# The last gate projection as three 16-bit products, its two weight blocks split and stored in the short sequence's queries

## The chip, the cores and the metric

The kernel runs on one core of a Trainium2 chip. The engines of a core work side by side, each through its own list of instructions in order: TensorE (PE, with its weight loads PEld), VectorE (DVE), ScalarE (ACT), GpSimd (POOL) and SyncE (SP), which here only issues transfers. They wait for each other at semaphores. The metric is the device time of one execution in microseconds (us).

## The reference

One layer of an encoder over two request groups with shared weights: a long sequence A of 512 tokens (four tiles of 128) and a short one B of 256 (two tiles), width 1024. A combined input projection feeds differential attention and a bidirectional mLSTM; their outputs go through `w_out`; then PEER picks 16 of 16384 experts for each of 8 heads and token. The change is in the part after that:

```
x = x + peer(rms_norm(x, norm_ffn), peer_wq, peer_subkeys, peer_u, peer_v)
gate = sigmoid(rms_norm(x, norm_ple) @ ple_w_gate)
x = x + (p[i] @ ple_w_proj) * gate
y = rms_norm(x, norm_final)
```

`ple_w_gate` is 1024x1024, `p[i]` has 256 columns. All inputs and outputs are f32.

## The kernel before, in words

The order of work is written out by hand for each engine. Sequence B goes first through its projections, mixing, attention, output projection and queries; then sequence A does the same, with B's expert search and row gathers (the rows of `peer_u`) as background work on VectorE. After that two long stages go over all 128 blocks of experts for A, "up" and "down", with gathered rows of `peer_v` for B as background; then come the gates and the last norm.

**Weight blocks.** A weight block is 1024x512. For B, each of its 13 blocks (`PER_SEQ`; 7 of `w_in`, 2 of `w_out`, 4 of `peer_wq`) is loaded raw in two halves (`load_raw`, L536, three raw buffers), and split into two 16-bit parts: ScalarE casts each half to a high part (`cast_w`, L1175), VectorE subtracts it from the raw value for the low part (`split_w`, L1554). A product of two f32 matrices is then three 16-bit products, high x high, high x low, low x high (`contract3`, L809). The split block is also stored to scratch memory `scr_w` (`store_block`, L541), and sequence A loads it from there already split (`load_block`, L547). There are two buffers `Ws` for split blocks. SP issues these transfers in the order of its list, and before A's first block it waits for all of B's stores (`w_stored`). The semaphore `w_split` counts split halves; `load_raw` and `store_block` wait for it.

**Queries of B** (`queries`). For each of 16 heads TensorE forms a query with `contract3` (L809), ScalarE copies it (L1333), TensorE scores it against the keys (L1012), ScalarE takes the scores (`take_scores`, L1320), and POOL writes them to memory (L717). `take_scores` has two buffers: it waits until the write two heads before has landed. ScalarE's casts of blocks 11 and 12 stand behind the fourth and eighth head; blocks and heads are counted from 0 where they have a number.

**Start of A.** TensorE forms the gate rows (`gate_rows`), VectorE copies them out of PSUM (L1577) into memory that lies over x rows of A (the mixer reads no x; SP loads these rows again later), and TensorE starts the projections (`project`), which wait for the first block. VectorE convolves what they give (L1589, L1591).

**The end.** The norm before the gates is done for A ("pleA", four tiles) and B ("pleB", two tiles). ScalarE squares (L1146), VectorE scales (L1532), TensorE transposes each tile in two halves into two PSUM banks (L785), ScalarE copies each half as f32 into `hT_all` (`norm_copies`, L1182), which frees the bank. Then for each of two column blocks and each tile a gate group: 8 f32 products with the gate block, 2 f32 products `p @ ple_w_proj` (`contract`, L791; one f32 product is two instructions in the trace). That makes 8 groups for pleA and 4 for pleB. ScalarE takes the sigmoid (L1485), VectorE multiplies and adds to x (`gated`, L2005, L2007). A group may start when the sum of the group two before is done. Between the gated sums of pleA VectorE adds the last 31 gathered rows of `peer_v` to B's x (L1870; shares 5, 5, 5, 5, 5, 4, 2), in four row buffers; POOL gathers a row (L727) when its buffer has been used. pleB needs B's x whole, so it starts after the last row. The two gate blocks come straight from `ple_w_gate`, long before, in the down stage.

```
contract(ps[:, 2 + 2 * (g % 2), :], lambda c: hT_all[:, c, t * P:(t + 1) * P], lambda c: W[:, n % 2, c, :])
contract(ps[:, 3 + 2 * (g % 2), :], lambda c: pT[:, c, t * P:(t + 1) * P],
         lambda c: wp[:, c, 512 * i:512 * i + 512], 2).then_inc(pg_done, 1)
```

## Time and profile before

| | |
|---|---|
| median of 3 runs | 2341.34 us (2328.17 to 2342.55) |
| the profiled execution | 2334.71 us, of which the span of the trace 2333.0 us |
| TensorE busy | 2122.9 us (91%) |
| VectorE busy | 1859.0 us (80%) |
| ScalarE busy | 838.9 us (36%) |
| GpSimd busy | 775.6 us (33%) |
| TensorE's granted clock, mean | 0.962 |

The profile is of one execution. Times in it count from the start of the span. Busy shares are means over stages with different limits; the chain that ended last is followed back from the last instruction, at each step to what released it or to the instruction before on its engine. "issue" in the chain is time in which the engine waited for nothing that the profile shows. In a row of the timeline, the bracket at its end is the engine's idle time just before and what ended it. Matmuls overlap, so the mean time of one is longer than its share of the busy time.

### The profile page before, as it was taken

The numbers are of one execution on the slowest core, as the hardware profiler recorded it, in microseconds if no ns is written. First come the engines' busy times: TensorE is split into PE (matmuls) and PEld (weight loads), VectorE is DVE, ScalarE is ACT, GpSimd is POOL, SyncE is SP. The second block draws the span as 40 slices with busy tenths as digits, with TensorE's granted clock in tenths as the row PEclk, the third lists the DMA queues.
The fourth block names the chain that finished last, engine by engine and source line by source line (L and its number), as shares of the span: only waits on it lengthen the run. The fifth ranks groups of instructions, "written<-read, shape, count | busy, mean of one in ns | idle before, by whom it ended". The sixth has DMA issues, their size and how long they took to land.

```text
span 2333.0 us, 28635 instructions
## 1 busy us (share of the span) xinstructions
PE 2122.9 (91%) x10566; PEld 1072.4 (46%) x10744; DVE 1859.0 (80%) x3479; ACT 838.9 (36%) x1244; POOL 775.6 (33%) x617
## 2 busy tenths in 40 slices
PE   6777998988897899899999999689999999999897
PEld 5345743544453354454454454234444444444443
DVE  6764297688678899999999978678888878889473
ACT  6443213244223344444444444222333232323203
POOL 0000101223342033333433455344444545444150
PEclk9888999999898999999999999889999999999998
DMA  8744623554686468888788899999999999999371
GB/s 319 290 166 159 230 92 134 180 191 152 219 326 204 162 248 312 305 284 330 281 287 302 323 369 350 385 393 388 389 388 386 377 363 347 376 391 383 113 243 55
DMA packets 234492, 652.78 MB, mean 280 GB/s; under 512 B 19056, under 2 KB 84976, under 8 KB 219760
## 3 DMA queue, kind: packets, MB, share of 16 engines
q1 hardware_dynamic: 136976, 302.76, 36.1%
q0 software_dynamic: 75776, 274.76, 32.5%
q10 hardware_dynamic: 21600, 73.41, 8.0%
q8 instruction: 86, 1.41, 0.2%
q14 instruction: 54, 0.44, 0.1%
HBM read 547.05 MB, written 103.81 MB: 279 GB/s over the span
## 4 chain that ended last, share of the span: by engine, by line
DVE 45%; PE 24%; DMA 19%; issue 4%; ACT 3%; POOL 3%; SPq 2%; DVEq 0%; ACTq 0%; POOLq 0%
DMA arena<-peer_v,pk 12%; PE ps L809 8%; DVE arena L1855 8%; PE ps L1106 8%; DVE arena L1749 5%; DMA arena<-peer_u,pk 4%; DVE arena L1870 4%; DVE arena L1947 3%; DVE arena L1942 3%; POOL arena L727 3%; PE ps L1062 3%; PE ps L791 2%; DVE arena L1979 2%; DVE pk L1777 2%; DVE pk L1774 2%
## 5 line engine op out<-in xcount | busy, mean ns | idle before, releaser
L1062 PE MATMUL ps<-arena 128*128 128x512 bf16 x2998 | 675.1, 384 | 31.0 <-DVE arena L1749 22.0
L1106 PE MATMUL ps<-arena 128*128 128x512 bf16 x3010 | 663.3, 380 | 28.0 <-DVE arena L1974 24.6
L727 POOL DMA_INDIRECT arena<-peer_u,pk x256 | 372.2, 1454 | 597.7 <-DVE pk L1855 555.4
L727 POOL DMA_INDIRECT arena<-peer_v,pk x256 | 355.7, 1389 | 427.4 <-DVE arena L1870 402.6
L1106 PEld LDWEIGHTS ps<-arena 128*128 128x128 bf16 x3072 | 300.9, 98 | 390.4 <-issue 25.8
L1062 PEld LDWEIGHTS ps<-arena 128*128 128x128 bf16 x3072 | 300.4, 99 | 383.8 <-DVE arena L1749 29.0
L809 PE MATMUL ps<-arena 128*128 128x512 bf16 (+1 forms) x2118 | 431.5, 358 | 11.3 <-DVE arena L1540 2.8
L1870 DVE SCALAR_TENSOR_TENSOR arena<-arena,pk 128x1024 f32<-128x1024 f32 x256 | 328.1, 1282 | 97.1 <-DMA arena<-peer_v,pk 89.9
L1855 DVE CUSTOM_DVE_ANT_0 arena<-arena 128x1024 f32<-128x1024 f32 x256 | 306.3, 1217 | 74.5 <-DMA arena<-peer_u,pk 73.6
L809 PEld LDWEIGHTS ps<-arena 128*128 128x128 bf16 x2160 | 214.1, 100 | 208.1 <-issue 31.8
L1463 ACT ACTIVATE arena<-arena 128x1024 bf16<-128x1024 f32 x128 | 134.6, 1054 | 440.6 <-DMA arena<-peer_v 294.3
L1425 ACT ACTIVATE arena<-ps 128x512 f32<-128x512 f32 x128 | 76.4, 597 | 319.3 <-PE ps L1062 279.3
L1749 DVE TENSOR_TENSOR arena<-arena 128x1024 bf16<-128x1024 f32 x128 | 156.1, 1220 | 7.7 <-ACT arena L1349 7.5
L1979 DVE TENSOR_TENSOR arena<-arena 128x1024 bf16<-128x1024 f32 x128 | 155.7, 1218 | 0.0
L1349 ACT ACTIVATE arena<-arena 128x1024 bf16<-128x1024 f32 x128 | 135.4, 1059 | 42.3 <-ACT arena L1425 25.2
L1436 ACT ACTIVATE arena<-ps 128x512 f32<-128x512 f32 x128 | 126.0, 1089 | 43.5 <-PE ps L1074 40.6
L791 PE MATMUL ps<-arena 128*128 128x512 f32 (+1 forms) x400 | 126.4, 470 | 1.4 <-ACT arena L1182 1.4
L710 POOL TENSOR_SCALAR_AFFINE_SELECT arena<-arena 128x128 f32<-128x128 f32 x48 | 18.2, 399 | 282.7 <-ACT arena L1229 282.2
L1974 DVE TENSOR_TENSOR arena<-arena 128x512 bf16<-128x512 f32 x128 | 87.4, 684 | 8.9 <-ACT arena L1468 8.9
L791 PEld LDWEIGHTS ps<-arena 128*128 128x128 f32 x400 | 66.4, 195 | 58.5 <-issue 56.4
L1969 DVE TENSOR_TENSOR arena<-arena 128x512 f32<-128x512 f32 x128 | 87.4, 684 | 1.2 <-DMA arena<-scr_gates 1.2
L1468 ACT ACTIVATE arena<-arena 128x512 bf16<-128x512 f32 x128 | 78.9, 616 | 24.2 <-DVE arena L1969 23.5
(182 smaller groups left out, 1708.9 us busy)
## 6 DMA issues: line engine op xcount, KB each, us to landing
arena<-uT SPq DMA_DIRECT2D x128, 512.0 KB, 5.6
arena<-peer_v SPq DMA_DIRECT2D x64, 1024.0 KB, 15.2
scr_gelu<-arena ACTq DMA_DIRECT2D x128, 256.0 KB, 5.3
scr_gates<-arena ACTq DMA_DIRECT2D x16, 2048.0 KB, 12.2
arena<-scr_gelu SPq DMA_DIRECT2D x64, 512.0 KB, 10.6
arena<-scr_gates SPq DMA_DIRECT2D x32, 1024.0 KB, 14.0
scr_w<-arena SPq DMA_DIRECT2D x13, 2048.0 KB, 12.1
arena<-scr_w SPq DMA_DIRECT2D x13, 2048.0 KB, 9.4
```

The lines of the kernel that those rows point to most:

```text
L727: g.indirect_dma_start(out=u_rows[place], out_offset=None, in_=peer_u if r < NS * NSLOT else peer_v, in_offset=bass.IndirectOffsetOnAxis(a ...
L791: mm = nc.tensor.matmul(out, lhs(c), rhs(c), start=(c == 0), stop=(c == n - 1))
L809: mm = nc.tensor.matmul(out, lhs(a, c), rhs(b, c), start=(c == 0 and a + b == 0), stop=(c == DC - 1 and a == 1))
L1062: mm = nc.tensor.matmul(ps[:, n % 2, :], w[n % 4][:, c, :], x[:, c, :], start=(c == 0 and w is uh and x is xh), stop=(c == DC - 1 and w is ...
L1106: mm = nc.tensor.matmul(ps[:, 2 * t + half, :], abf[b][:, pa, k, t * P:(t + 1) * P], vbf[b][:, pv, k, half * 512:half * 512 + 512], start= ...
L1349: a.activation(uh[n % 4], uf[:, n % 4].rearrange("p (c n) -> p c n", c=DC), ACT.Copy).then_inc(uh_done, 1)
L1436: ins = a.activation(gst[p % 2][:, :, at:at + 4].rearrange("p k t -> p t k"), ps[:, 2 + 2 * (u % 2) + b, :].rearrange("p (t k) -> p t k", ...
L1463: a.activation(vbf[b][:, 0, k], vf[b][:, k], ACT.Copy).then_inc(vh_done, 1)
L1749: v.tensor_tensor(ul[n % 4], x, uh[n % 4], ALU.subtract).then_inc(u_split, 1)
L1855: v.tensor_tensor_reduce(x, x, xn[:, i], 1.0, 0.0, ALU.mult, ALU.add, dots[:, i, k:k + 1]).then_inc(row_used, 1)
L1870: v.scalar_tensor_tensor(x, u_rows[place], coef[:, i, k:k + 1], x, ALU.mult, ALU.add).then_inc(row_used, 1)
L1979: v.tensor_tensor(vbf[b][:, 1, k], vf[b][:, k], vbf[b][:, 0, k], ALU.subtract).then_inc(vl_done, 1)
```

## The change

The gate products (pleA, pleB) are formed with `contract3` from 16-bit parts. For this, `ple_w_gate`'s two blocks become blocks 13 and 14 of B: they are loaded raw, cast, split and stored behind block 12, in B's queries. Both use one buffer, `Xs`, over the x rows of A; so the cast of block 14 waits until block 13's store has landed. The casts stand behind the tenth and fourteenth head on ScalarE (h = 9 and 13). SP waits for 15 stores instead of 13 before A's first block, VectorE's copy of A's gate rows, which lies over the same memory, waits for them too, and POOL's `pads` waits for 15 split blocks. In the down stage the two blocks are loaded from `scr_w`. `hT_all` holds two 16-bit parts: ScalarE writes the high part (`norm_halves`), VectorE the low part (`low_parts`), and this subtract, no longer ScalarE's copy, frees the PSUM bank for the next transposes.

```diff
         Ws = [halves(W_AT + b * 4096, 4096, 2, DC, 512) for b in range(2)]
+        Xs = halves(X_AT, 4096, 2, DC, 512)
+        Ws_of = lambda n: Ws[n % 2] if n < PER_SEQ else Xs
...
-        hT_all = view(PRE_AT, DC, TOK)
+        hT_all = halves(PRE_AT, DC * TOK, 2, DC, TOK)
...
-        scr_w = nc.dram_tensor("scr_w", (PER_SEQ, P, DC * 512), F32, kind="Internal").ap()
+        scr_w = nc.dram_tensor("scr_w", (PER_SEQ + 2, P, DC * 512), F32, kind="Internal").ap()
...
+        def raw_source(n):
+            return w_source(n if n < PER_SEQ else n + PER_SEQ)
...
-                sp.dma_start(raw[b % 3], w_source(n).rearrange("(c p) n -> p c n", p=P)[:, 4 * part:4 * part + 4],
+                sp.dma_start(raw[b % 3], raw_source(n).rearrange("(c p) n -> p c n", p=P)[:, 4 * part:4 * part + 4],
...
             def store_block(n):
                 sp.wait_ge(w_split, 2 * (n + 1))
-                sp.dma_start(scr_w[n], W[:, n % 2].rearrange("p c n -> p (c n)")).then_inc(w_stored[n % 2], 16)
+                src = W[:, n % 2].rearrange("p c n -> p (c n)") if n < PER_SEQ else view(X_AT, 4096)
+                sp.dma_start(scr_w[n], src).then_inc(w_stored[n % 2], 16)
 
             def load_block(n):
                 sp.wait_ge(*block_read(n - 2))
-                src = scr_w[n - PER_SEQ].rearrange("p (c n) -> p c n", c=DC) if n < 2 * PER_SEQ else \
-                    w_source(n).rearrange("(c p) n -> p c n", p=P)
+                src = scr_w[n - PER_SEQ].rearrange("p (c n) -> p c n", c=DC)
                 sp.dma_start(W[:, n % 2], src).then_inc(w_ready[n % 2], 16)
...
                     for i in range(2):
-                        sp.wait_ge(w_stored[i], 16 * ((PER_SEQ + 1 - i) // 2))
+                        sp.wait_ge(w_stored[i], 16 * ((PER_SEQ + 3 - i) // 2))
                     for n in range(first, first + NIN + 2):
                         load_block(n)
...
                 if s == "B":
                     load_raw(NIN + 3, 1)
-                    for n in range(NIN + 4, PER_SEQ):
+                    for n in range(NIN + 4, PER_SEQ + 2):
                         load_raw(n, 0)
                         store_block(n - 2)
                         load_raw(n, 1)
-                    store_block(PER_SEQ - 2)
-                    store_block(PER_SEQ - 1)
+                    store_block(PER_SEQ)
+                    store_block(PER_SEQ + 1)
...
-            pool.wait_ge(w_split, 2 * PER_SEQ)
+            pool.wait_ge(w_split, 2 * (PER_SEQ + 2))
             pads("A")
...
                         if g >= 2:
                             pe.wait_ge(pp_used, g - 1)
-                        contract(ps[:, 2 + 2 * (g % 2), :], lambda c: hT_all[:, c, t * P:(t + 1) * P], lambda c: W[:, n % 2, c, :])
+                        contract3(ps[:, 2 + 2 * (g % 2), :], lambda a, c: hT_all[:, a, c, t * P:(t + 1) * P],
+                                  lambda b, c: Ws[n % 2][:, b, c, :])
                         contract(ps[:, 3 + 2 * (g % 2), :], lambda c: pT[:, c, t * P:(t + 1) * P],
                                  lambda c: wp[:, c, 512 * i:512 * i + 512], 2).then_inc(pg_done, 1)
...
-            def norm_halves(k, n, into):
+            def norm_halves(k, n, into, first=0):
                 for i in range(2 * n):
-                    t, half = i // 2, i % 2
+                    t, half = first + i // 2, i % 2
...
             def cast_w(n):
 
-                if n >= 2:
+                if n == PER_SEQ:
+                    act.wait_ge(N["hn"], norms_before("mixA", "hn") + 4)
+                elif n > PER_SEQ:
+                    act.wait_ge(w_stored[PER_SEQ % 2], 16 * (PER_SEQ // 2 + 1))
+                elif n >= 2:
                     act.wait_ge(*block_read(n - 2))
                     act.wait_ge(w_stored[n % 2], 16 * (n // 2))
                 out_proj = NIN <= n < NIN + 2
...
                     else:
-                        ins = a.activation(Ws[n % 2][:, 0, 4 * part:4 * part + 4], raw[b % 3], ACT.Copy)
+                        ins = a.activation(Ws_of(n)[:, 0, 4 * part:4 * part + 4], raw[b % 3], ACT.Copy)
                     ins.then_inc(w_hi, 1)
...
+                    if s == "B" and h in (9, 13):
+                        cast_w(PER_SEQ + h // 12)
...
             norm("pleA", range(4), junk2, ready=(x_done, 1, 1))
-            norm_copies("pleA", 4, hT_all)
+            norm_halves("pleA", 4, hT_all)
             gates_of(0, 7)
             act.wait_ge(row_used, 2 * NS * NSLOT)
             norm("pleB", range(4, NT), junk2)
             gates_of(7, 8)
-            norm_copies("pleB", 2, hT_all, 4)
+            norm_halves("pleB", 2, hT_all, 4)
...
             def low_parts(k, i):
-                into = {"mixB": hT["B"], "mixA": hT["A"], "ffnB": hF["B"], "ffnA": hF["A"]}[k]
+                into = {"mixB": hT["B"], "mixA": hT["A"], "ffnB": hF["B"], "ffnA": hF["A"]}.get(k, hT_all)
+                t = i + (4 if k == "pleB" else 0)
                 for half in range(2):
                     dve.wait_ge(N["hi"], norms_before(k, "hi") + 2 * i + half + 1)
-                    at = (slice(None), slice(4 * half, 4 * half + 4), slice(i * P, (i + 1) * P))
+                    at = (slice(None), slice(4 * half, 4 * half + 4), slice(t * P, (t + 1) * P))
                     v.tensor_tensor(into[:, 1][at], ps[:, half, :].rearrange("p (c n) -> p c n", c=4), into[:, 0][at],
                                     ALU.subtract).then_inc(N["hT"], 1)
...
                     else:
-                        ins = v.tensor_tensor(Ws[n % 2][:, 1, 4 * part:4 * part + 4], raw[b % 3],
-                                              Ws[n % 2][:, 0, 4 * part:4 * part + 4], ALU.subtract)
+                        ins = v.tensor_tensor(Ws_of(n)[:, 1, 4 * part:4 * part + 4], raw[b % 3],
+                                              Ws_of(n)[:, 0, 4 * part:4 * part + 4], ALU.subtract)
                     ins.then_inc(w_split, 1)
...
@@ -1566,12 +1572,19 @@
                         scaled(k, tiles, i - 1, gain, loads, into)
                     if i >= 2 and k == "mixA":
                         low_parts(k, i - 2)
-                if k == "mixA":
+                    if i >= 3 and k == "pleA":
+                        low_parts(k, i - 3)
+                if k in ("pleA", "pleB"):
+                    low_parts(k, len(tiles) - 2)
+                if k in ("mixA", "pleA", "pleB"):
                     low_parts(k, len(tiles) - 1)
 
             def gate_rows(s):
                 q = Q[s]
                 dve.wait_ge(gw_ready, 32)
+                if s == "A":
+                    for i in range(2):
+                        dve.wait_ge(w_stored[i], 16 * ((PER_SEQ + 3 - i) // 2))
...
                 if s == "B":
-                    for n in range(NIN + 3, PER_SEQ):
+                    for n in range(NIN + 3, PER_SEQ + 2):
                         split_w(n)
```

Line numbers of the changed file are a little higher than those of the profile before (L536 is now L541, L541 is L547, L547 is L552, L1175 is L1185, L1320 and L1333 are L1323 and L1336, L1532 is L1537, L1870 is L1883, L2005 is L2018).

On SP, from the raw loads of block 11's second half and block 12's first half to A's loads, the list was as follows (`peer_wq` and `ple_w_gate` are raw halves loaded, `scr_w<-arena` a store, `arena<-scr_w` a load for A):

```order
L536 DMA arena<-peer_wq 128x4x512 [waits w_split] x2
L541 DMA scr_w<-arena 128x4096 [waits w_split]
L536 DMA arena<-peer_wq 128x4x512 [waits w_split]
L541 DMA scr_w<-arena 128x4096 [waits w_split] x2
L547 DMA arena<-scr_w 128x4096 [waits pq_done_B,w_stored1,w_stored0]
L547 DMA arena<-scr_w 128x4096 [waits pq_done_B]
```

and is now:

```order
L541 DMA arena<-peer_wq 128x4x512 [waits w_split] x2
L547 DMA scr_w<-arena 128x4096 [waits w_split]
L541 DMA arena<-peer_wq 128x4x512 [waits w_split]
L541 DMA arena<-ple_w_gate 128x4x512 [waits w_split]
L547 DMA scr_w<-arena 128x4096 [waits w_split]
L541 DMA arena<-ple_w_gate 128x4x512 [waits w_split] x2
L547 DMA scr_w<-arena 128x4096 [waits w_split]
L541 DMA arena<-ple_w_gate 128x4x512 [waits w_split]
L547 DMA scr_w<-arena 128x4096 [waits w_split] x2
L552 DMA arena<-scr_w 128x4096 [waits pq_done_B,w_stored1,w_stored0]
L552 DMA arena<-scr_w 128x4096 [waits pq_done_B]
```

Four raw halves and two stores have come in, all ahead of A's first load.

On ScalarE, from the cast of block 12 (two halves, 128x2048) on, heads 8 and later followed each other:

```order
L1175 ACTIVATE arena<-arena 128x2048 [waits raw_ready0,w_stored0,pq_done_B]
L1175 ACTIVATE arena<-arena 128x2048 [waits raw_ready1]
L1333 ACTIVATE arena<-ps 128x256 [waits ps_done,pq_done_B]
L1320 ACTIVATE arena<-ps 128x256 [waits score_out1_B,ps_done]
L1333 ACTIVATE arena<-ps 128x256 [waits ps_done,pq_done_B]
L1320 ACTIVATE arena<-ps 128x256 [waits score_out0_B,ps_done]
L1333 ACTIVATE arena<-ps 128x256 [waits ps_done,pq_done_B]
L1320 ACTIVATE arena<-ps 128x256 [waits score_out1_B,ps_done]
```

Now two casts stand between them, behind heads 9 and 13, counted from 0 (of the rows in between, those of heads 10 to 12 are left out):

```order
L1336 ACTIVATE arena<-ps 128x256 [waits ps_done,pq_done_B]
L1323 ACTIVATE arena<-ps 128x256 [waits score_out1_B,ps_done]
L1336 ACTIVATE arena<-ps 128x256 [waits ps_done,pq_done_B]
L1323 ACTIVATE arena<-ps 128x256 [waits score_out0_B,ps_done]
L1185 ACTIVATE arena<-arena 128x2048 [waits raw_ready2,norm_hn]
L1185 ACTIVATE arena<-arena 128x2048 [waits raw_ready0]
L1336 ACTIVATE arena<-ps 128x256 [waits ps_done,pq_done_B]
...
L1336 ACTIVATE arena<-ps 128x256 [waits ps_done,pq_done_B]
L1323 ACTIVATE arena<-ps 128x256 [waits score_out0_B,ps_done]
L1185 ACTIVATE arena<-arena 128x2048 [waits raw_ready1,w_stored1]
L1185 ACTIVATE arena<-arena 128x2048 [waits raw_ready2]
L1336 ACTIVATE arena<-ps 128x256 [waits ps_done,pq_done_B]
```

The second pair waits for `w_stored1`, the landing of block 13's store; the copies of heads 14 and 15 stand behind it.

On VectorE, the norm before pleA's gates ended with two scalings, and the first gated sum followed:

```order
L1514 TENSOR_SCALAR small<-small 128x1 [waits norm_ssq]
L1515 RECIPROCAL small<-small 128x1 [waits dve_step]
L1532 SCALAR_TENSOR_TENSOR arena<-arena,small 128x1024 [waits norm_rstd]
L1514 TENSOR_SCALAR small<-small 128x1 [waits norm_ssq]
L1515 RECIPROCAL small<-small 128x1 [waits dve_step]
L1532 SCALAR_TENSOR_TENSOR arena<-arena,small 128x1024 [waits norm_trans,norm_rstd] x2
L2005 TENSOR_TENSOR arena<-ps,arena 128x512 [waits pg_sig]
L2007 TENSOR_TENSOR arena<-arena 128x512 [waits dve_step]
```

Now the low parts come in between; a transposed half waits for the one two before it to be subtracted:

```order
L1519 TENSOR_SCALAR small<-small 128x1 [waits norm_ssq]
L1520 RECIPROCAL small<-small 128x1 [waits dve_step]
L1537 SCALAR_TENSOR_TENSOR arena<-arena,small 128x1024 [waits norm_trans,norm_rstd]
L1546 TENSOR_TENSOR arena<-ps,arena 128x4x128 [waits norm_hi] x2
L1537 SCALAR_TENSOR_TENSOR arena<-arena,small 128x1024 [waits norm_trans,norm_rstd]
L1546 TENSOR_TENSOR arena<-ps,arena 128x4x128 [waits norm_hi] x6
L2018 TENSOR_TENSOR arena<-ps,arena 128x512 [waits pg_sig]
L2020 TENSOR_TENSOR arena<-arena 128x512 [waits dve_step]
```

Eight subtracts have come in, two of them ahead of the fourth scaling; pleB has four more.

## Rows read from the trace of the kernel before

**Rows 1.** The page's chain that ended last: shares of the span by engine.

```profile
DVE 45%; PE 24%; DMA 19%; issue 4%; ACT 3%; POOL 3%; SPq 2%; DVEq 0%; ACTq 0%; POOLq 0%
```

**Rows 2.** That chain by time, the end: start us, us, engine, tile, line.

```profile
2209.05 8.87 PE ps L791 x20
...
2219.90 1.29 DVE arena L1870
...
2221.45 1.93 POOL arena L727
...
2225.08 6.09 DMA arena<-peer_v,pk
...
2276.90 1.29 DVE arena L1870
...
2287.96 34.62 PE ps L791 x80
```

**Rows 3.** Groups of instructions by shape, 2200 to 2333 us.

```profile
L791 PE MATMUL ps<-arena 128*128 128x512 f32 x240 | 103.5, 593 | 1.4 <-ACT arena L1182 1.4
...
L1870 DVE SCALAR_TENSOR_TENSOR arena<-arena,pk 128x1024 f32<-128x1024 f32 x31 | 39.8, 1283 | 11.0 <-DMA arena<-peer_v,pk 9.8
```

**Rows 4.** Timeline, queries of the short sequence: start, us, engine, line [idle before].

```profile
248.12 3.70 ACT L1175 ACTIVATE arena<-arena 128x2048 bf16<-128x2048 f32 x2
...
250.05 4.49 DVE L1554 TENSOR_TENSOR arena<-arena 128x2048 bf16<-128x2048 f32 x2 [8.17 <-ACT arena L1175]
...
252.98 0.39 ACT L1320 ACTIVATE arena<-ps 128x256 f32<-128x256 f32 x1
...
261.18 9.98 SPq L547 DMA_DIRECT2D arena<-scr_w x2
...
271.93 10.54 PE L809 MATMUL ps<-arena,gw 128*36 128x512 bf16 x48
```

**Rows 5.** The chain by time at the start of the long sequence.

```profile
283.53 10.32 PE ps L809 x47
...
294.50 0.50 DVE arena L1589
```

**Rows 6.** Lines 536 (raw loads) and 547 (block loads), 190 to 300 us.

```profile
L536 SPq DMA_DIRECT2D arena<-peer_wq x5: 367/368/378, 202.9 to 239.7; - x5
...
DMA to landing us min/median/max: 5.1/6.8/8.1
...
L547 SPq DMA_DIRECT2D arena<-scr_w x2: 320/320/320, 261.2 to 270.8; - x2
...
DMA to landing us min/median/max: 8.5/8.9/9.4
```

**Rows 7.** Timeline: query heads after a pause and later; copies of finished projections.

```profile
218.52 7.31 PE L809 MATMUL ps<-arena 128*128 128x256 bf16 x48 [1.41 <-DVE arena L1540]
...
226.12 2.78 PE L809 MATMUL ps<-arena 128*128 128x256 bf16 x24
...
293.87 0.60 ACT L1193 ACTIVATE arena<-ps 128x512 f32<-128x512 f32 x1 [4.58 <-PE ps L809]
...
299.05 0.60 ACT L1193 ACTIVATE arena<-ps 128x512 f32<-128x512 f32 x1 [4.58 <-PE ps L809]
```

**Rows 8.** Line 1540, the low parts of the earlier norms: ns min/median/max.

```profile
L1540 DVE TENSOR_TENSOR arena<-ps,arena x24: 679/690/693, 13.6 to 616.6; 128x512 bf16<-128x512 f32 x24
```

**Rows 9.** Timeline, third scaling of the norm before the gates.

```profile
2203.36 1.28 DVE L1532 SCALAR_TENSOR_TENSOR arena<-arena,small 128x1024 f32<-128x1024 f32 x1 [0.48 <-PE ps L785]
```

**Rows 10.** Line 541, the stores of split blocks, 190 to 300 us.

```profile
L541 SPq DMA_DIRECT2D scr_w<-arena x4: 338/422/504, 205.6 to 254.6; - x4
...
DMA to landing us min/median/max: 6.6/11.3/12.9
```

**Rows 11.** Stretches: length, busy of PE, PEld, DVE, ACT, POOL, PEclk, DMA share, GB/s.

```profile
215.00:220.00 5.00, 3.42 (x16) 2.54 (x17) 2.52 (x5) 3.60 (x5) 0.00 (x0) 0.50 0.23 95
```

**Rows 12.** ScalarE's waits, 200 to 285 us: total, times, longest.

```profile
ACT arena L1320 <- DMA scr_scores<-arena: 16.4, 6, 6.9
```

More of the change, by code:

```diff
@@ L1171, in cast_w @@
                         for c in range(4):
[L1172 removed]
+                            ins = a.activation(Ws_of(n)[:, 0, 4 * part + c], raw[b % 3][:, c], ACT.Copy,
                                                scale=again08 if part == 0 else mgain[:, c:c + 1])
                     else:
[L1175 removed]
+                        ins = a.activation(Ws_of(n)[:, 0, 4 * part:4 * part + 4], raw[b % 3], ACT.Copy)
                     ins.then_inc(w_hi, 1)
[L1178 to L1183 removed]
             def take_projection(s, i, grp):
```

7 lines of the change are left out of this document (removed).

## The prediction

> **What bounds the kernel now.** I read the page's header and chain first: the chain that ended last is split between VectorE, TensorE and DMA, so no single engine is the bound and each stage has to be read by itself [rows 1]. The change touches two stages: the query heads of the short sequence (about 205 to 283 us) and the end of the kernel (2200 to 2333 us).
>
> At the end, the chain in order of time tells two different stories. In the last four gate groups ("pleB") the chain is TensorE without a break: 80 matmuls in 34.62 us from 2287.96 [rows 2]. In the first eight groups ("pleA") it is not. After the first group (2209.05 to 2217.9) the chain goes to VectorE's row updates (L1870), from there to GpSimd's gathers, to a gather's landing (6.09 us) and back to a row update, and so on until the last of the 31 updates ends at 2278.2 [rows 2, 3]. Those 31 take 58.3 us, 1.88 us each, though one costs 1.28: four buffers and the round trip of a gather set the pace. TensorE's eight groups end at about the same time, by chance. What starts this row chain is the first gated sum, and that waits for the first gate group.
>
> In the short sequence's queries, the chain is TensorE, with ScalarE and score writes between; after its last head TensorE does the long sequence's gate rows (271.93, 10.54 us), and the long sequence's first projection starts at 283.53 [rows 4, 5]. Its weight block was loaded at 261.18 in some 8.9 us [rows 4, 6], so it lay ready some 13 us early: that is the cover this edge has. Behind it VectorE's convolutions are the chain from 294.5 on [rows 5], and VectorE, in order, has nothing else to do before them. A late first projection therefore moves all that follows by the same time.
>
> **The change part by part.**
>
> *Gate products.* A group was 20 f32 matmul instructions (16 gate, 4 for p @ proj) at 0.43 us: 240 took 103.5 us [rows 3], 8.65 a group [rows 2]. It becomes 24 16-bit matmuls of 128x512 and the same 4. Such 24 take 5.18 us in the long sequence's projection, the distance between two copies of a finished group (293.87 and 299.05) [rows 7]; with 4 x 0.43 that is 6.9 us. TensorE saves 1.74 us a group, 20.8 us over twelve.
>
> *Norms before the gates.* Each half of a tile got one ScalarE copy; now VectorE subtracts as well, 0.69 us [rows 8], and only the subtract gives the PSUM half back to the transposes. VectorE's third scaling starts at 2203.36 [rows 9]. I follow it: scaling done 2204.64, two subtracts 2206.0, tile 1 transposed about 2206.9, fourth scaling 2208.2, two subtracts 2209.6; then tile 2 and tile 3 each need transpose 0.7, copy 0.6, subtract 0.69 in a row, and the second half comes 0.7 behind: 2214.0. The first group starts 5.0 us late, ends 5.0 - 1.74 = 3.3 us late, and so do the 31 row updates, since nothing in their round trip has changed. In pleB two tiles cost about 1.0 us more, and four groups save 4 x 1.74 = 6.9 us. The end: +3.3 + 1.0 - 6.9 = **-2.6 us**. Bounds: -8.6 where the subtracts cost nothing (-1.74 - 6.9), and about 0 where all twelve stand in a row (12 x 0.69 = 8.3).
>
> *Two more blocks in the queries.* Four raw loads, four casts, four subtracts and two stores are new; both blocks use one buffer (the long sequence's x rows), so the cast of block 14 waits until block 13's store has landed, and SP's load of the long sequence's first block waits for all stores. One after another:
> - Block 13's first cast can start when head 8's scores are taken, 253.4; ScalarE's cast of half a block is 1.85, VectorE's subtract 2.25 [rows 4].
> - Its second half is loaded only when half of block 12 is split: 250.05 + 2.25 = 252.3. Raw loads land in 6.8 us in the median: 259.1 [rows 6]. Cast and subtract: 263.2. Stores land in 11.3 us in the median, three of the four with raw loads beside them: 274.5 [rows 10]. The store that stood alone took 6.6: issued at 254.6, it let the load go at 261.18 [rows 4, 10].
> - Two casts and the last subtract of block 14: 5.95, to 280.5. Its store, alone, 6.6: 287.1. The load of the first block, 8.9 to 9.4 [rows 6]: **296.2**, where it started at 283.53: +12.7.
>
> Low and high: the stores at 6.6 and everything else at its shortest gives 291, +7; store 13 at 12.9, store 14 at 11.3, the load at 9.4 gives 303, +19.
>
> Behind the waiting cast on ScalarE stand the copies of heads 14 and 15, so TensorE idles in the last heads, does the gate rows from about 280 to 291, and idles again until 296. That hides the gate rows and VectorE's copies of them (VectorE's new wait for the stores ends at 287, before they are done).
>
> TensorE's clock after such a pause: at 215 to 220, after idle and transposes, the granted clock was 0.50, half of 2.4 GHz, and 48 matmuls took 7.31 us where 24 take 2.78 at full clock [rows 7, 11]. That is 1.75 us more, which I add; without it the term would be 0. The middle: 12.7 + 1.75 = **+14.5** (7 to 21).
>
> *Score writes.* The POOL queue's writes of scores share the DMA engines with 8 MB more of SP's. ScalarE waited six times for them, 16.4 us in all, 6.9 at most [rows 12]; three more heads now fall into the crowded stretch. I count them as hidden behind the wait for block 13's store. The Trainium skill, "DMA: Bandwidth & Descriptors", section "Queues, rings and completion order", says that a DMA engine serves its queues in turn, a packet each; by that rule a write of 128 KB never stands behind a whole weight block, and the term is nothing, as I take it. The trace's 6.9 us speaks against relying on it; what that would cost is the third rival.
>
> *Elsewhere.* The gate blocks come in the middle of the long stages from scratch memory instead of the input, the same 2 MB each, long before they are used, so nothing. POOL's pads wait for two more blocks and are needed only by the convolutions.
>
> The sum on the profiled execution (2334.71): +14.5 - 2.6 = +11.9, 2346.6. That execution is 6.6 below the median of the runs; on the median it would be 2353.2. I forecast **2350 us**, between the two.
>
> **Rivals.**
> 1. *The row chain isn't the bound of pleA.* Then all twelve groups count: -20.8 + 6 = -14.8 at the end, with the middle 2341. For it: TensorE and the rows ended together. Against: the chain runs through the gathers from 2219.9 to 2278.2 [rows 2].
> 2. *The stores are hidden.* If the raw loads and stores land as fast as the shortest, and ScalarE's casts slip in, the first projection starts little later: 2341 - 2.6, about 2339. For it: 13 us of cover. Against: store, cast, store, load stand in a row through one buffer. It decides where the chain above is shorter than about 284.
> 3. *The other side: score writes in the crowd.* If heads 10 to 12 each wait the longest seen, 6.9 instead of 3.06 a head, the second cast moves by 3 x 3.8 = 11.5, and the middle is 26: 2341 + 26 - 2.6 = 2365, and with store 14 also crowded 2370. It decides from a landing of about 7 us on.
> 4. *1 and 2 together*: 2341 - 14.8 = 2326.
>
> **How the numbers follow.** Forecast 0.67, rival 1 0.06, rival 2 0.12, rival 3 0.13, rival 4 0.02. The range takes the forecast's bounds (2341 + 7 - 2.6 less the 6.6 of the two bases: 2339; 2341 + 21 - 2.6: 2360), and reaches to rival 2's edge and into rival 3: 2336 to 2366. About 1% (23 us) is what a measurement can tell from no change. Even all 20.8 us of TensorE's saving would stay inside it, so faster by over 1% has 0.02. Slower by over 1% means above 2365: most of rival 3 and the forecast's far end, 0.13. Within 1%: 0.85.
>
> **What would show it.** Right: in the changed trace the cast of block 14 on ScalarE waits for a store's landing by some 5 us or more around 270; the first load of the long sequence leaves SP around 285 to 290 instead of 261; the first long projection starts around 296. In the end a gate group takes 6.9 us, the first starts some 5 us after where it would have, TensorE waits between the eight groups of pleA, and the last four take 28 us. Wrong: a first projection at 284 (rival 2), eight groups without gaps and rows that follow them faster than 1.88 us each (rival 1), waits of ScalarE for score writes that add up to 30 us or more (rival 3).

## The result, and the profile after

The changed kernel takes 2348.62 us in the median of 13 runs (2344.55 to 2361.95), the kernel before 2337.25 in as many (2325.96 to 2342.55): a ratio of **1.0064**, 95% interval 1.0049 to 1.008. That is 15 us slower by the ratio (the two medians lie 11.4 apart), and within 1%, as forecast (2350, range 2336 to 2366). The profiled execution has a span of 2346.4 us, 13.4 more than before, at a mean granted clock of 0.956 (0.962).

The page's chain that ended last, of the changed kernel, shares by engine:

```profile
PE 46%; DVE 36%; DMA 10%; ACT 3%; issue 3%; POOL 2%; SPq 1%; DVEq 0%; ACTq 0%; POOLq 0%
```

More of it runs through TensorE than in [rows 1], less through DMA. This says little by itself: the chain follows what happened to end last in one execution, over all stages. So I went by the two stages, and asked of each how much later it ends than before.

**The middle.** The changed kernel's chain by time (start us, us, what), from block 13's second cast to the first long projection:

```profile
256.70 1.80 ACT arena L1185
258.52 4.50 DVE arena L1560 x2
263.05 12.82 DMA scr_w<-arena
275.89 1.92 ACT arena L1185
...
277.83 1.83 DVE arena L1560
...
280.04 2.29 DVE arena L1560
...
282.36 6.69 DMA scr_w<-arena
289.06 9.20 DMA arena<-scr_w
298.40 13.30 PE ps L814 x48
```

Cast, subtract, store, cast, subtract, store, load: the row of steps that the prediction wrote down, and nothing else of more than 0.4 us between them. The first long projection starts at 298.40 where it started at 283.53 [rows 5], 14.9 later. Its first group is slow as well: ScalarE's first copy of a finished group came at 293.87 - 5.18 = 288.69 before [rows 7] and comes at 306.54 now, 17.9 later. The changed kernel's stretches there (us: length, PE busy, granted clock, DMA share, GB/s):

```profile
295.00:300.00 5.00, 1.60 (x4) 0.72 1.00 428
300.00:305.00 5.00, 5.00 (x15) 0.60 0.62 259
305.00:310.00 5.00, 5.00 (x24) 1.00 0.00 0
```

**The end.** The changed kernel's timeline of TensorE (start, us, engine, line, operation, tiles, shape, count; in brackets the idle time before and what ended it):

```profile
2211.20 1.94 PE L790 MATMUL ps<-ident,arena 128*128 128x128 f32 x8 [6.88 <-DVE arena L1537]
2215.28 1.94 PE L790 MATMUL ps<-ident,arena 128*128 128x128 f32 x8 [2.14 <-DVE arena L1546]
...
2225.31 7.23 PE L814 MATMUL ps<-arena 128*128 128x512 bf16 x24 [1.42 <-DVE arena L1546]
2232.38 1.88 PE L796 MATMUL ps<-arena 128*128 128x512 f32 x4
2234.10 5.34 PE L814 MATMUL ps<-arena 128*128 128x512 bf16 x24
...
2264.81 5.35 PE L814 MATMUL ps<-arena 128*128 128x512 bf16 x24 [2.45 <-DVE arena L2020]
...
2299.55 1.97 PE L790 MATMUL ps<-ident,arena 128*128 128x128 f32 x8 [7.48 <-DVE arena L1537]
...
2305.53 8.07 PE L814 MATMUL ps<-arena 128*128 128x512 bf16 x24 [1.41 <-DVE arena L1546]
```

The gates start 14.1 us after the first transpose (7.7 before), the first group takes 7.23 + 1.73 us, the later ones 5.2 + 1.7, and in pleA TensorE now waits for gated sums (VectorE, L2020). The same stretch's groups by shape (busy us, mean ns | idle before):

```profile
L814 PE MATMUL ps<-arena 128*128 128x512 bf16 x288 | 70.5, 405 | 10.0 <-DVE arena L2020 7.2 <-DVE arena L1546 2.8
L1883 DVE SCALAR_TENSOR_TENSOR arena<-arena,pk 128x1024 f32<-128x1024 f32 x31 | 39.9, 1288 | 10.5 <-DMA arena<-peer_v,pk 9.5
...
L796 PE MATMUL ps<-arena 128*128 128x512 f32 x48 | 22.6, 592 | 0.0
```

TensorE's gates took 103.5 us [rows 3] and take 70.5 + 22.6 = 93.1. The 31 row updates cost what they did. From the first transpose to the end of the trace it was 131.7 us and is 135.2: **+3.5**. One pair of executions is a thin base for this, so here are all that were profiled: the seven whose end has this form without a further edit (the changed kernel and the runs below) take 134.9 to 136.2 us, the two with the f32 end (before and `middle_only`) 131.7 and 132.5.

**The sum.** The middle is 17.7 us late when A's mixing goes on (the same products there, 391.7 before); the last stage starts 9.9 late (first transpose 2201.31, now 2211.20); the end adds 3.5: 13.4. Some 8 us were given back on the way, of which some 5 are the base's own. TensorE's waits in the down stage (us in total, times, longest) of the kernel before, 1860 to 2040 us, were

```profile
PE ps L1106 <- DVE arena L1974: 4.0, 3, 1.9
```

and the changed kernel has no such row. Is that the change? In 14 profiled executions of 14 kernels the wait stands three times (4.0 before, 4.3 in `a0_first`, 3.9 in `mid_all`, below) and is absent or 0.2 in eleven, with and without the change. From the first to the last product of the down stage these three take 670.0 to 671.3 us, the eleven 664.7 to 666.0: it goes with the execution, not with the kernel, and the execution before carried some 5 us that most do not. The other 2 to 3 us lie before the down stage; the up stage alone takes 771.5 to 777.4 us from execution to execution, with and without the change, so one pair of traces cannot tell them from chance.

### The profile page after: what moved, and what is told of

It is laid out like the page before. It is cut to its first block, busy times and chain, and to the rows that moved or that the text cites. A ratio compares the mean times of both kernels' runs of the same rounds, so it can differ in the third digit from the quotient of the medians.

```text
span 2346.4 us, 29034 instructions
## 1 busy us (share of the span) xinstructions
PE 2124.2 (91%) x10840; PEld 1067.8 (46%) x10840; DVE 1877.8 (80%) x3495; ACT 843.3 (36%) x1248; POOL 763.5 (33%) x617
## 4 chain that ended last, share of the span: by engine, by line
PE 46%; DVE 36%; DMA 10%; ACT 3%; issue 3%; POOL 2%; SPq 1%; DVEq 0%; ACTq 0%; POOLq 0%
PE ps L1111 28%; PE ps L814 9%; DVE arena L1868 6%; DVE arena L1762 4%; DMA arena<-peer_u,pk 4%; PE ps L1067 4%; DVE arena L1960 3%; DVE arena L1955 2%; DVE pk L1790 2%; DVE pk L1787 2%; DVE arena L1604 2%; DVE pk L1789 2%; POOL arena L732 1%; DVE arena L1788 1%; DMA scr_scores<-arena 1%
## 5 line engine op out<-in xcount | busy, mean ns | idle before, releaser
L1111 PE MATMUL ps<-arena 128*128 128x512 bf16 x3072 | 665.1, 380 | 19.3 <-DVE arena L1987 19.3
L814 PE MATMUL ps<-arena 128*128 128x512 bf16 (+1 forms) x2448 | 508.5, 365 | 23.1 <-DVE arena L2020 7.2
L732 POOL DMA_INDIRECT arena<-peer_v,pk x256 | 345.7, 1350 | 436.6 <-DVE arena L1883 410.0
L1111 PEld LDWEIGHTS ps<-arena 128*128 128x128 bf16 x3072 | 301.0, 98 | 383.4 <-issue 22.2
L1067 PEld LDWEIGHTS ps<-arena 128*128 128x128 bf16 x3072 | 300.3, 99 | 384.0 <-DVE arena L1762 29.1
L1883 DVE SCALAR_TENSOR_TENSOR arena<-arena,pk 128x1024 f32<-128x1024 f32 x256 | 328.4, 1283 | 74.4 <-DMA arena<-peer_v,pk 67.3
L814 PEld LDWEIGHTS ps<-arena 128*128 128x128 bf16 x2448 | 243.5, 100 | 267.5 <-issue 51.2
L1560 DVE TENSOR_TENSOR arena<-arena 128x2048 bf16<-128x2048 f32 x26 | 58.5, 2288 | 50.0 <-ACT arena L1185 50.0
L1079 PE MATMUL ps<-arena 128*128 128x128 bf16 x1024 | 70.8, 221 | 16.5 <-DVE arena L1960 16.5
## 6 DMA issues: line engine op xcount, KB each, us to landing
arena<-scr_gates SPq DMA_DIRECT2D x32, 1024.0 KB, 17.9
```

What stands on the lines that cost most here:

```text
L732: g.indirect_dma_start(out=u_rows[place], out_offset=None, in_=peer_u if r < NS * NSLOT else peer_v, in_offset=bass.IndirectOffsetOnAxis(a ...
L814: mm = nc.tensor.matmul(out, lhs(a, c), rhs(b, c), start=(c == 0 and a + b == 0), stop=(c == DC - 1 and a == 1))
L1067: mm = nc.tensor.matmul(ps[:, n % 2, :], w[n % 4][:, c, :], x[:, c, :], start=(c == 0 and w is uh and x is xh), stop=(c == DC - 1 and w is ...
L1111: mm = nc.tensor.matmul(ps[:, 2 * t + half, :], abf[b][:, pa, k, t * P:(t + 1) * P], vbf[b][:, pv, k, half * 512:half * 512 + 512], start= ...
L1883: v.scalar_tensor_tensor(x, u_rows[place], coef[:, i, k:k + 1], x, ALU.mult, ALU.add).then_inc(row_used, 1)
```

## Experiments

**The two halves apart.** `tail_only` has the gates in three products, on two blocks that are split anyway; `middle_only` splits and stores the two blocks, and leaves the gates in f32.

```diff
 # tail_only, against the kernel before: split blocks 11 and 12 stand in for the gate's
-                src = scr_w[n - PER_SEQ].rearrange("p (c n) -> p c n", c=DC) if n < 2 * PER_SEQ else \
-                    w_source(n).rearrange("(c p) n -> p c n", p=P)
+                src = scr_w[n - PER_SEQ if n < 2 * PER_SEQ else n - PER_SEQ - 2].rearrange("p (c n) -> p c n", c=DC)
...
 # middle_only, against the changed kernel
...
-                        contract3(ps[:, 2 + 2 * (g % 2), :], lambda a, c: hT_all[:, a, c, t * P:(t + 1) * P],
-                                  lambda b, c: Ws[n % 2][:, b, c, :])
+                        contract(ps[:, 2 + 2 * (g % 2), :], lambda c: hT_all[:, c, t * P:(t + 1) * P], lambda c: W[:, n % 2, c, :])
...
```

> The end of the change without its work in the short sequence's queries: no blocks 13 and 14, the gate products read two split blocks of peer_wq that lie in scratch memory already (so the gates are not those of ple_w_gate; everything else is computed). The prediction's sum says -2.6 us against the kernel before. The trace after, read by stages, says +3.5 (the gates start 6.4 us late after the norm, the first groups of pleA and pleB run at half clock). The rival of a TensorE bound end says -15. In the trace the first projection of the long sequence should start at 283.5 as before.

> The work in the queries alone: blocks 13 and 14 are loaded, split and stored as in the changed kernel, but the gates are formed in f32 from ple_w_gate as before. If the late load of the long sequence's first block is what the change costs: first projection near 298 (before 283.5), the total +15 to +18 us, and the end as before (gates 8.6 us each, rows paced by gathers). If the score writes were no part of it or the delay were absorbed by later stages: below +10.

Measured: `tail_only` 2333.43 us, ratio 0.9991 (0.9976 to 1.0007); `middle_only` 2347.34, 1.0043 (1.0012 to 1.0075). In the traces the loss of the middle is all in `middle_only` (first copied projection 304.90, +16.2; its end takes 132.5 us) and the longer end in `tail_only` (136.2 us, +4.5). So the middle is the cost. That the end is no gain is what the traces say; the run times alone do not: by its ratio `tail_only` is 2 us below before (5.6 below to 1.6 above), where its trace says 4.5 above. That difference of some 6 us, 0.3%, stays open.

**What bounds pleA.** Five of the 31 row updates are put ahead of the first gated sum, in the changed kernel (`rows_first`) and in the one before (`rows_first_f32`).

```diff
-TAIL_SHARE = (5, 5, 5, 5, 5, 4, 2, 0)
+TAIL_SHARE = (5, 5, 5, 5, 4, 2, 0, 0)
+TAIL_FIRST = 5
...
             norm("pleA", range(4), wbc2, 4, hn2)
+            background(TAIL_EARLY)
```

> The changed kernel, with five of the 31 row updates of peer_v put before the first gated sum instead of behind it (VectorE idles there 9.7 us for the first gate group). If the row chain bounds pleA and its start is what counts: pleA ends 8 to 10 us earlier, the total is 8 to 10 us less than the changed kernel. If TensorE bounds pleA: no more than 2 us. If the rows only delay the first gated sum and with it the groups behind: 0.

> The kernel before with the same five row updates put ahead of the first gated sum. TensorE's eight f32 groups take 68.6 us and end with the rows, so by the row chain theory this gains nothing here, 0 to -1 us: TensorE becomes the bound at once. If rows alone were the bound it would gain 8 to 10 us as well.

Measured: `rows_first` 2339.79, ratio 1.0007 (0.9994 to 1.0021); `rows_first_f32` **2326.87, ratio 0.9958 (0.9939 to 0.9976)**, a version faster than both kernels. Counted from the first of the last transposes, in us, out of the timelines:

| | first gated sum | last row ends | pleB's transposes | pleB's gates | end |
|---|---|---|---|---|---|
| before | 17.3 | 76.9 | 82.1 | 86.7 | 131.7 |
| changed | 23.7 | 83.1 | 88.4 | 94.3 | 135.2 |
| `rows_first` | 23.4 | 74.9 | 80.2 | 85.7 | 125.5 |
| `rows_first_f32` | 18.3 | 69.6 | 77.6 | 80.8 | 125.8 |

With the same products, the order of the rows alone takes 9.7 us off the changed kernel's end and 5.9 off that of before. So the row chain, with pleB's norm behind it, is the bound of pleA in both. With the rows out of the way the two forms of the products end at the same place (125.5 and 125.8), and the f32 form is bound by TensorE, whose transposes of pleB follow the last gate product without a wait. TensorE's timeline of `rows_first_f32`:

```profile
2205.65 68.93 PE L793 MATMUL ps<-arena 128*128 128x512 f32 x160 [0.69 <-ACT arena L1184]
2274.42 1.04 PE L787 MATMUL ps<-ident,arena 128*128 128x128 f32 x8
...
2277.66 34.60 PE L793 MATMUL ps<-arena 128*128 128x512 f32 x80 [0.74 <-ACT arena L1184]
```

and the same of before:

```profile
2209.05 68.94 PE L791 MATMUL ps<-arena 128*128 128x512 f32 x160 [0.69 <-ACT arena L1182]
2283.44 3.84 PE L785 MATMUL ps<-ident,arena 128*128 128x128 f32 x16 [5.45 <-DVE arena L1532]
2287.96 34.60 PE L791 MATMUL ps<-arena 128*128 128x512 f32 x80 [0.69 <-ACT arena L1182]
```

The 5.45 us in which TensorE waited for pleB's norm are gone, and right behind the gates eight transposes take 1.04 us, where sixteen took 3.84. I had missed this in the expectation of `rows_first_f32`: rows and gates ending together is no balance where the next norm can start only after the last row.

**The steps of the middle, one at a time.** Block 14 gets a buffer of its own (`two_buffers`), the scores of B four buffers (`score4`), or A's first load goes between the two stores (`a0_first`).

```diff
 # two_buffers
-        Ws_of = lambda n: Ws[n % 2] if n < PER_SEQ else Xs
+        EXTRA = (X_AT, VM_AT)
+        Ws_of = lambda n: Ws[n % 2] if n < PER_SEQ else Xs[n - PER_SEQ]
...
 # score4
...
-                    if h >= 2:
-                        act.wait_ge(score_out[s][h % 2], 16 * (h // 2))
+                    if h >= NB[s]:
+                        act.wait_ge(score_out[s][h % NB[s]], 16 * (h // NB[s]))
...
 # a0_first
-                    for i in range(2):
-                        sp.wait_ge(w_stored[i], 16 * ((PER_SEQ + 3 - i) // 2))
-                    for n in range(first, first + NIN + 2):
+                    for n in range(first + 1, first + NIN + 2):
                         load_block(n)
...
                     store_block(PER_SEQ)
+                    for i in range(2):
+                        sp.wait_ge(w_stored[i], 16 * ((PER_SEQ + 1 - i) // 2))
+                    load_block(PER_SEQ)
                     store_block(PER_SEQ + 1)
```

> The changed kernel with a buffer of its own for block 14 (memory of the short sequence's mixer, free by then), so its cast no longer waits for block 13's store. If that wait is the link: the first cast of block 14 comes several us before 275.9 and the first long projection several us before 298.4. If the score writes hold ScalarE just as long (in the trace after, the cast waited 0.2 us for the store, and the scores ahead of it 7.3 us for their writes): within 1 us of it.

> The changed kernel with four buffers for the short sequence's scores instead of two, so that ScalarE need not wait for the writes of scores. If those waits (24.2 us in seven) are part of the delay: the cast of block 13 starts about 3 us earlier (253.5 instead of 256.6), its store follows as much earlier, and the first projection starts 2 to 4 us before 298.4. If the stores alone set the time: the same 298 within 1 us.

> The changed kernel with SP's load of the long sequence's first block put between the stores of blocks 13 and 14, no longer behind both. If the load behind the stores is the last link: the block is there long before it is needed, and the first projection starts when the gate rows are copied, about 294 instead of 298.4, with less of a pause of TensorE. If the casts are the link: no change.

Measured: ratios 1.0093 (1.006 to 1.0126), 1.0095 (1.0058 to 1.0131), 1.0054 (1.002 to 1.0089), from two, two and five runs. These times are too few to rank the three against the changed kernel's 1.0064, so I read the places in the traces. The second pair of casts on ScalarE's timeline, and the row before it where that waits; first `two_buffers`, then `score4`:

```profile
271.67 0.38 ACT L1325 ACTIVATE arena<-ps 128x256 f32<-128x256 f32 x1 [5.74 <-DMA scr_scores<-arena]
...
274.50 3.70 ACT L1187 ACTIVATE arena<-arena 128x2048 bf16<-128x2048 f32 x2
```

```profile
274.66 3.71 ACT L1187 ACTIVATE arena<-arena 128x2048 bf16<-128x2048 f32 x2 [7.91 <-DMA scr_w<-arena]
```

It came at 275.89 in the changed kernel. Without the wait for the store it stands behind the score writes; without the score writes it waits 7.9 us for the store. Two holds of nearly the same length, and each edit removes one. `a0_first` takes away TensorE's 5.2 us between gate rows and projection (first copy 297.31, -9.2) but leaves the gate rows at 280.55 (281.76 in the changed kernel).

**Together.** `mid_both` joins the first two, `mid_all` all three.

> The changed kernel with both middle edits at once: a buffer of its own for block 14, and four score buffers for the short sequence. Apart they moved the second pair of casts by -1.4 us (own buffer) and -1.2 us (four buffers) and the first long projection by -1.9 and -0.5 us. Theory one, two holds in a row, each of which keeps the cast where it is when the other is gone (the score writes at 273.8, the store of block 13 at 275.9): with both gone the cast comes right after its raw load, near 265 us, some 10 us earlier, the gate rows of the long sequence near 275.5 (281.8 in the changed kernel), the second store near 273 (282.4) and the first long projection near 291 to 293 (298.4). Theory two, the Scalar Engine's own extra work of 7.4 us of casts or the DMA engines' rate sets it: the cast stays after 270 and the first long projection after 296. Time: by theory one 5 to 7 us under the changed kernel, ratio near 1.003; by theory two 1.006.

> The kernel of mid_both with the long sequence's first weight load ahead of the second store, as in a0_first. a0_first alone took the wait of TensorE between the gate rows and the first long projection away (products +9 us against +17.5). Theory one: what is left is the lateness of the gate rows, 275.5 against 271.9, so the first long projection near 287 (283.5 before), and the middle costs +4 us in all; ratio near 1.0025. Theory two (casts and DMA rate set the gate rows): gate rows at 280.5 as in a0_first, first long projection near 292, +9 us, ratio 1.0045.

Measured: 2343.3 us, ratio 1.0043 (1.002 to 1.0067), and 2339.29, 1.0018 (0.9996 to 1.004). The timeline of `mid_both`:

```profile
268.07 3.70 ACT L1189 ACTIVATE arena<-arena 128x2048 bf16<-128x2048 f32 x2
...
274.55 10.54 PE L818 MATMUL ps<-arena,gw 128*36 128x512 bf16 x48
...
281.49 0.80 SPq L555 DMA_DIRECT2D arena<-scr_w  x2
...
291.34 8.96 PE L818 MATMUL ps<-arena 128*128 128x512 bf16 x35 [6.25 <-DMA arena<-scr_w]
```

Casts at 268 instead of 276, gate rows at 274.55 (expected 275.5), projection at 291.34 (expected 291 to 293): neither edit moved the projection by 2 us alone, both move it by 7. In `mid_all` gate rows at 272.62 and the projection at 287.24 (expected 287), first copy 294.09: **+5.4 of the +17.9 are left**.

```profile
272.62 10.54 PE L819 MATMUL ps<-arena,gw 128*36 128x512 bf16 x48
...
285.56 1.40 DVE L1596 TENSOR_SCALAR arena<-ps,small 36x512 f32<-36x512 f32 x2 [12.13 <-DMA scr_w<-arena]
...
287.24 24.94 PE L819 MATMUL ps<-arena 128*128 128x512 bf16 x105 [4.08 <-DVE arena L1596]
...
294.09 0.60 ACT L1201 ACTIVATE arena<-ps 128x512 f32<-128x512 f32 x1 [20.98 <-PE ps L819]
```

So theory one holds: the two holds and the order on SP were most of the cost, not the 7.4 us of casts nor the DMA engines' rate. TensorE still waits 4.1 us there, for VectorE's copy of the gate rows, which in my edit goes on waiting for both stores.

**TensorE's clock at the end.** `warm` adds unused 16-bit products ahead of, between and behind the last transposes of the changed kernel.

```diff
             def norm_transposes(k, tiles, out_of):
+                if k == "pleA":
+                    pe.wait_ge(x_done, 1)
+                    wait_block(2 * PER_SEQ)
+                    spin(0, 24)
+                    pe.wait_ge(x_done, 4)
+                if k == "pleB":
+                    spin(6, 30)
...
+                        if half == 0 and k == "pleA" and 0 < i < 3:
+                            spin(6, 8)
...
-            pe.wait_ge(x_done, 3)
             for k, tiles in (("pleA", range(4)), ("pleB", range(4, NT))):
                 norm_transposes(k, tiles, hn2)
+                spin(6, 6)
```

> The changed kernel with 24 and 30 dummy 16-bit matmuls of 128x512 into a free PSUM bank while TensorE waits for the norms before pleA and pleB, and 6 to 8 in the gaps between the tiles' transposes. If the half clock after a pause costs what the trace says: the first gate group of pleA takes 5.2 + 1.7 instead of 7.2 + 1.7, that of pleB 5.2 instead of 8.1, the transposes are shorter, and the total is 4 to 6 us less. If the dummies stand in the way of the transposes, or the clock falls all the same: no gain or a loss of a few us.

Measured: 2344.05 us in three runs, ratio 1.0057 (1.0025 to 1.0089). Stretches of 5 us (length, PE busy, granted clock, DMA share, GB/s), the changed kernel first:

```profile
2215.00:2220.00 5.00, 2.58 (x11) 0.50 0.00 0
2220.00:2225.00 5.00, 3.24 (x15) 0.50 0.01 3
2225.00:2230.00 5.00, 4.69 (x13) 0.58 0.00 0
```

and `warm`, whose transposes start 1.6 us earlier:

```profile
2215.00:2220.00 5.00, 3.77 (x24) 1.00 0.00 0
2220.00:2225.00 5.00, 4.82 (x24) 1.00 0.00 0
2225.00:2230.00 5.00, 5.00 (x21) 1.00 0.00 0
```

The gates start 11.5 us after the first transpose instead of 14.1, the first gated sum stands at 19.3 instead of 23.7, and the end at 130.8 instead of 135.2. In both kernels the first transpose starts 2.0 us after VectorE's last sum of the down stage, so the unused products did not push it back. Ahead of pleB's gates the clock fell in `warm` as well (0.55 from 2295 to 2300, 0.77 from 2300 to 2305), so the edit takes away only a part of the low clock. By the traces that part is worth 4.4 us of the changed kernel's end; three runs cannot tell 1.0057 from 1.0064, so the run times neither show this gain nor exclude it.

**All of it, and the same in f32.** `all_edits` is `mid_all` with the rows first and the warm TensorE; `rows_warm_f32` is `rows_first_f32` with unused f32 products ahead of and between pleA's transposes.

> The kernel of mid_all with five row updates ahead of the first gated sum and with TensorE kept busy by unused products ahead of and between the last transposes. Middle as mid_all (+4 us, or +9 by the rival). End, counted from the first of the last transposes: 131.7 us before, 135.2 in the changed kernel, 125.5 with the rows first, 130.8 with the warm TensorE; the rows stay the bound of the long sequence's groups, so the warm TensorE adds to the rows' gain only at the short sequence's groups (-2 us): 123 to 124. Sum against before: +4 -8 = -4 us, ratio 0.998; by the rival +1 us, 1.0005. If the three-product form paid anything that the other form does not get from the same two edits, this kernel would be under rows_first_f32 (0.9958); expected is that it is not.

> The kernel before with five row updates first (rows_first_f32, ratio 0.9958) and unused 32-bit products ahead of the last transposes of the long sequence. Its TensorE showed a granted clock of 0.50 in the transposes and 1.00 from the second half of the first gate group; there is no pause before the short sequence's transposes. Transposes are paced by the normalisation on the Vector Engine, so the clock can only give back the slow part of the first group: first gated sum at 17.3 instead of 18.3 us after the first transpose, end 125 instead of 125.8; ratio 0.9955. If the clock were worth as much as in the changed kernel (4.4 us), 0.994.

Measured: `all_edits` 2328.08 us, ratio 0.9988 (0.9966 to 1.001), its end 124.1 us (expected 123 to 124). By the ratios it is some 18 us faster than the changed kernel; that it is faster than before the interval does not show. It is not under `rows_first_f32` (0.9958), as expected: with five rows moved, the f32 gates do without the split, its stores and the unused products, and nothing here shows the three products ahead of them. `rows_warm_f32` came to 1.0002 (0.9983 to 1.0021), a miss: its timeline of TensorE shows why.

```profile
2188.37 10.57 PE L780 MATMUL ps<-arena 128*128 128x512 f32 x24 [1.38 <-DVE arena L2008]
2198.77 1.04 PE L798 MATMUL ps<-ident,arena 128*128 128x128 f32 x8
```

The unused f32 products take 10.57 us where the 16-bit ones of `warm` take 5.35, and the transposes wait for them: the first starts 6.9 us after VectorE's last sum of the down stage, where it is 2.0 in `warm`. The run tells what too much of a filler costs, and nothing on the clock. Its expectation also misread the trace: in `rows_first_f32` the granted clock was 1.00 from 2205.87 on, right behind the start of the gates at 2205.65, so the first group had no slow half to give back.

## Why the prediction held, and where it didn't

- **The chain of the middle: right.** Block 13 split at 263.0 (forecast 263.2), its store landed at 275.9 (274.5), block 14 split at 282.4 (280.5), its store landed at 289.1 (287.1), the projection at 298.4 (296.2). The store beside other transfers took 12.8 where I took 11.3, the median of [rows 10]; that is most of the 2.2. The load of the first block went out at 289.1, as forecast (285 to 290).
- **The clock behind the pause: too small.** I took 1.75 us, from heads of 256 columns [rows 7]; the first copy shows 17.9 - 14.9 = 3.0. Granted clock 0.72 at 295 to 300 and 0.60 at 300 to 305, between the levels of 1.2 and 2.4 GHz. The middle was +14.5 in the sum and is +17.7.
- **Score writes hidden: right in the changed kernel, and by 0.2 us.** ScalarE waited 24.2 us for them in 7 waits (16.4 in 6 before [rows 12]). The changed kernel's timeline of ScalarE, the last of the long ones and the cast behind it:

```profile
273.82 0.38 ACT L1323 ACTIVATE arena<-ps 128x256 f32<-128x256 f32 x1 [7.28 <-DMA scr_scores<-arena]
...
275.89 3.71 ACT L1185 ACTIVATE arena<-arena 128x2048 bf16<-128x2048 f32 x2 [0.17 <-DMA scr_w<-arena]
```

  The store landed 2.1 us after that write, and with the head's other copies done in between the cast waited only 0.17 us for it. The sign that I had named, a cast that waits some 5 us or more for the store, did not show: ScalarE spent that time on the score writes. The first cast of block 13 was held by a score write too, until 256.6, and its second half could go on at 258.5, 0.2 us after its raw load had landed. Behind one wait stood another of nearly the same length, which `two_buffers` and `score4` show. The writes of 128 KB landed, from 200 us on, first before and then changed, in

```profile
DMA to landing us min/median/max: 2.2/4.9/7.8
```

```profile
DMA to landing us min/median/max: 2.2/6.7/9.1
```

  The rule that I cited from the Trainium skill, "DMA: Bandwidth & Descriptors", section "Queues, rings and completion order", lets an engine drain a whole packet of several descriptors of one queue before it goes to the next; I had read it as if that were little. The landing times speak against that reading; how long such a turn is, no run here shows.
- **Row chain as the bound of pleA: right** (`rows_first`). TensorE waits between the groups as forecast, 7.2 us in all, though in four places of seven. Rival 1 falls, and rival 4 with it.
- **The end: wrong in sign by the traces**, +3.5 for -2.6; the interval of `tail_only` (-5.6 to +1.6) would still hold the -2.6. By the traces the steps that failed are two terms. First group: I had it end 3.3 us late (5.0 - 1.74); its sum came 6.5 late, because the gates started 6.4 later and this group saved nothing: half of it ran at the lower clock and it took 8.96 us, where the f32 group took 8.87. Last four groups: 4.1 us saved, not 6.9, since the first of them took 8.07 + 1.72. pleB's norm cost 1.45 (1.0). The terms 6.5 + 1.45 - 4.1 make 3.8, less 0.2 that the rows gained. The Trainium skill, "TensorE: Matmul & The Clock Gate", section "What's actually happening", says that the clock is halved or not by how busy the array has lately been. The trace agrees: 0.50 through the transposes with their waits, and 1.00 ahead of pleA's gates in `warm`, with 4.4 us gained. The prediction counted the lower clock in the middle and forgot it at the end.
- **The total: right, partly by luck.** The terms that I had were 9 us too small together (3.2 in the middle, 6.1 at the end); some 8 us were given back between the two stages, 5 of them a slow down stage of that one execution of before; and the forecast stood 3.4 above the sum, towards the median. Without these 5 us the traces differ by some 18; the ratio says 15.0 (11.5 to 18.7), my sum said 11.9.
- **Rival 2** (stores hidden) falls by the chain; **rival 3** (score writes in the crowd) came within 0.2 us of deciding: the two writes of 265.1 and 266.6 landed in 8.6 and 8.7 us, above the 7 from which it was to decide, but ScalarE's waits came to 24.2 us, not to 30.

## What to carry to other kernels

Less work for TensorE pays only where TensorE's end decides; here the end hung on a chain of gathered rows, and moving five row updates ahead gained what twelve shorter products could not. Two waits that end close together have to be removed together: alone neither edit moved the projection by 2 us, both by 7. And where a change puts pauses around TensorE, add the first group at the lower clock to the cost: 3 us in the middle and about 4.4 at the end, against 1.74 us saved in a group.

## What the runs showed of the hardware

- 24 products of 128x512 in 16 bit took 5.18 us at full granted clock, 7.23 and 8.07 us as the first after transposes with pauses. The first f32 group took 8.87 against 8.65: the f32 kernels have no subtract between their transposes and so shorter pauses, and in the three traces with such an end (before, `middle_only`, `rows_first_f32`) the clock was full from 0.3 us behind the start of their gates at the latest. When it rose differs with the execution: in that of before the stretch ahead of the first gate products (from 2209.05) shows it,

```profile
2204.31:2207.31 3.00, 2.77 (x17) 0.79 0.00 0
2207.31:2210.31 3.00, 2.31 (x11) 1.00 0.02 5
```

  while in `rows_first_f32`, with the same transposes, it was 0.50 and 0.58 in the two stretches of 3 us ahead of the gates, which started 8.8 us after the first transpose instead of 7.7.
- Small writes land late beside large transfers of another queue. In the changed kernel the four writes of 128 KB issued from 274.5 to 281.7, between the two stores or less than 2 us beside one, landed in 2.2 to 2.3 us; the one issued at 283.43, beside the second store, took 5.9; those beside stores and raw loads up to 9.1. The 2 MB store among other transfers took 12.8, the next, beside that one small write, 6.7.
